# The SSM's state input products ahead of the last latent projection on TensorE

### Which function is being tuned?

```python
h = rms_norm(x, mix_norm)
c_q, c_kv, k_pe, u_ssm, conv_a, conv_g = split(h @ w_in)      # widths 256, 128, 32, 256, 256, 256
# attention
q  = rms_norm(c_q,  q_a_norm)  @ w_uq      # 8 heads of 96
kv = rms_norm(c_kv, kv_a_norm) @ w_ukv     # 8 heads of 64 + 64
q, k = rms_norm(q, q_norm), rms_norm(k, k_norm)   # then rotary, scores, softmax, values
# SSM: 16 groups of 16 channels, 64 complex states each
bu = einsum('blgc,gpc->blgp', u, b_bar)    # state inputs
xs = associative_scan(a, bu)               # x_t = lam_bar * x_(t-1) + bu_t
y  = einsum('blgp,gcp->blgc', xs, c_mat).real + d_skip * u
z = gelu(y);  y_ssm = z * sigmoid(z @ w_glu)
```

### Which lines change?

The state input products become a function that is called inside the loop of latent projections, behind the first half of the last block (`m == 2 and half == 0`); ahead of them all 8 tiles' column sums of the queries' latents are made at once, where before 4 were made there and 4 behind the second half. The last half projection now follows the state inputs.

```diff
+            def step_inputs():
+
+                hi(R_V)
+                for k in range(2):
+                    for r in range(NPAIR):
+                        for h in range(2):
+                            last = pe.matmul(psum[h * S:(h + 1) * S, 4 + 2 * k + r // 4, (r % 4) * P:(r % 4 + 1) * P],
+                                             WT[:, k, r, h * S:(h + 1) * S], U[:, 2 * r + h, :], start=True, stop=True)
+                last.then_inc(hi_filled, 1)
+
             for m, c0 in enumerate((CQ0, CQ0 + P, CKV0)):
                 for half in range(2):
                     project(F_LAT(half, m), half, c0)
                     if m == 2 and half == 0:
                         sums = lo(F_SSQ)
-                        sum_cq(0, NT // 2)
-            sum_cq(NT // 2, NT).then_inc(cq_summed, 1)
-            hi(R_V)
-            for k in range(2):
-                for r in range(NPAIR):
-                    for h in range(2):
-                        last = pe.matmul(psum[h * S:(h + 1) * S, 4 + 2 * k + r // 4, (r % 4) * P:(r % 4 + 1) * P],
-                                         WT[:, k, r, h * S:(h + 1) * S], U[:, 2 * r + h, :], start=True, stop=True)
-            last.then_inc(hi_filled, 1)
+                        sum_cq(0, NT).then_inc(cq_summed, 1)
+                        step_inputs()
 
             pe.wait_ge(lat_squared, 3)
             pe.wait_ge(cq_sums_saved, 1)
```

### Where does the old version spend its time?

One profiled execution on the slowest core, in us unless ns is written; L12 is line 12 of the kernel. 1 busy time (PEld: TensorE's weight loads), 2 busy tenths in 40 slices (PEclk: granted clock), 3 DMA queues, 4 the chain that ended last, 5 costly groups with the idle time before them and its releaser, 6 DMA issues.

```text
span 1164.3 us, 16373 instructions
## 1 busy us (share of the span) xinstructions
PE 1103.8 (95%) x5646; PEld 796.9 (68%) x5646; DVE 967.4 (83%) x1235; ACT 732.8 (63%) x882; POOL 488.1 (42%) x357
## 2 busy tenths in 40 slices
PE   5999999899998899998899999999999999999996
PEld 3457465766676677878776777666677766666885
DVE  5999989866666736477999999999999999999994
ACT  6521227765465543223578888888888888888872
POOL 4222012379971000112325776666676654333313
PEclk9999999999999999999899999999999999999999
DMA  8300010000006012236989999999999999999983
GB/s 272 124 1 1 1 20 10 1 1 2 1 2 253 1 37 64 100 123 241 376 292 386 391 397 394 388 388 391 396 401 401 389 386 385 387 412 398 398 284 74
DMA packets 39344, 261.06 MB, mean 224 GB/s; under 512 B 14791, under 2 KB 15539, under 8 KB 25466
## 3 DMA queue, kind: packets, MB, share of 16 engines
q1 hardware_dynamic: 30698, 243.03, 52.5%
q0 software_dynamic: 8592, 17.33, 6.1%
HBM read 248.59 MB, written 22.68 MB: 233 GB/s over the span
## 4 chain that ended last, share of the span: by engine, by line
PE 70%; DVE 13%; DMA 6%; ACT 5%; issue 5%; POOLq 0%; SPq 0%; POOL 0%; DVEq 0%; ACTq 0%
PE psum L2483 18%; PE psum L2065 8%; PE psum L2548 8%; PE psum L2386 6%; DMA w<-in_w 5%; PE psum L2274 4%; PE psum L2502 4%; DVE arena L1252 3%; PE psum L2304 3%; PE psum L2118 3%; ACT w_high L1144 2%; PE psum L2524 2%; PE psum L2531 2%; PE psum L2292 2%; PE psum L2473 2%
## 5 line engine op out<-in xcount | busy, mean ns | idle before, releaser
L1822 DVE TENSOR_TENSOR w_rest<-w,w_high 128x2048 fp32r<-128x2048 f32 x136 | 307.2, 2283 | 24.7 <-ACT w_high L1134 21.1
L1134 ACT ACTIVATE w_high<-w 128x2048 fp32r<-128x2048 f32 x136 | 256.6, 1912 | 53.6 <-PE psum L2483 24.9
L714 POOL COPY idx<-arena 128x2 int32 (+1 forms) x34 | 91.6, 2693 | 143.5 <-DMA out<-arena,idx 142.6
L1901 DVE TENSOR_TENSOR w_rest<-w,w_high 128x2048 fp32r<-128x2048 f32 x66 | 147.8, 2278 | 1.3 <-ACT w_high L1144 1.3
L2483 PE MATMUL psum<-w_high,xgT_high 128*128 128x512 f32 x320 | 129.5, 405 | 6.5 <-DVE xgT_rest L1894 6.4
L2483 PE MATMUL psum<-w_rest,xgT_high 128*128 128x512 f32 x320 | 126.6, 396 | 0.0
L2483 PE MATMUL psum<-w_high,xgT_rest 128*128 128x512 f32 x320 | 126.0, 394 | 0.0
L1144 ACT ACTIVATE w_high<-w 128x2048 fp32r<-128x2048 f32 x66 | 122.5, 1906 | 1.7 <-DMA w<-in_w 1.7
L569 POOL TENSOR_SCALAR st<-st 128x1 f32<-128x1 f32 (+1 forms) x21 | 7.3, 347 | 260.2 <-ACTq L1076 84.3
L721 POOL DMA_INDIRECT out<-arena,idx x32 | 90.8, 2837 | 46.7 <-DVE arena L1921 42.7
L708 POOL DMA_INDIRECT arena<-h_scratch,idx x33 | 90.7, 2749 | 28.6 <-POOL idx L705 28.6
(11 more groups left out here) (360 smaller groups left out, 2361.4 us busy)
## 6 DMA issues: line engine op xcount, KB each, us to landing
w<-in_w SPq DMA_DIRECT2D x102, 2048.0 KB, 13.8
arena<-in_x SPq DMA_DIRECT2D x5, 1024.0 KB, 9.2
h_scratch<-arena SPq DMA_DIRECT2D x8, 512.0 KB, 2.6
out<-arena SPq DMA_DIRECT2D x8, 512.0 KB, 3.6
arena<-in_x SPq DMA_DIRECT2D x1, 3072.0 KB, 20.2
arena<-in_w_in SPq DMA_DIRECT2D x1, 2688.0 KB, 11.7
arena<-in_w_in SPq DMA_DIRECT2D x1, 2048.0 KB, 13.9
wout_y_raw<-in_w_out SPq DMA_DIRECT2D x1, 2048.0 KB, 7.9
```

The lines of the kernel that those rows point to most:

```text
L714: pool.tensor_copy(idx[:, 2 + b, :], tabi[:, bass.ds(col, 1), :].rearrange("p a k -> p (a k)")).then_inc(idxs_copied, 1)
L1134: act.activation(w13h[k][:, c, :], w13[b][k][:, c, :], ACT.Copy).then_inc(W13H_READY[k], 1)
L1822: dve.tensor_tensor(w13l[b][k][:, c, :], w13[b][k][:, c, :], w13h[k][:, c, :].bitcast(F32), S_).then_inc(W13_SPLIT[k], 1)
L1901: dve.tensor_tensor(w2l[b][:, c, :], w2s[b][:, c, :], w2h[:, c, :].bitcast(F32), S_).then_inc(w2_split, 1)
```

### What were the times without the change?

| what | us |
|---|---|
| time, median of 3 runs | 1165.17 (1164.87 to 1167.88) |
| the profiled execution's own time | 1166.16 |
| its span | 1164.3 |
| TensorE busy | 1103.8 (95%) |
| VectorE busy | 967.4 (83%) |
| ScalarE busy | 732.8 (63%) |
| GpSimd busy | 488.1 (42%) |
| TensorE at L2153, the state inputs | 164.12 to 167.77 |
| TensorE at L2160, column sums of the keys' and values' latents | from 167.77 |
| TensorE at L2168 and L2172, tiles 1 to 7, without idle | 176.12 to 206.2 |
| VectorE from the first rotation to head 0 | 167.88 to 228.0 |

### Faster or slower?

About level: a run takes 0.46% more time than it did.

| | before | after |
|---|---|---|
| median of 6 runs, us | 1165.22 | 1172.12 |
| lowest and highest run, us | 1164.87, 1169.44 | 1170.55, 1173.48 |
| the profiled execution's own time, us | 1166.16 | 1173.48 |
| its span, us | 1164.3 | 1171.5 |

The ratio after to before is 1.0046, with a 95% interval of 1.0033 to 1.006: the change makes the kernel slower by 4 to 7 us. That is outside the range of the prediction. One run of the kernel before in the slow state (1342.74 us) is left out of the ratios.

A forecast was written before the change was run, and what follows sets the result against it. VectorE's sum of tile 4's squared queries, waiting for ScalarE's square, was taken as the last wait: 2.7 us late against 0.96 us slack, about 1.8 us later. So 1165.2 + 1.8 = 1167.0 us, range 1164.2 to 1169.6.

The forecast's parts named there:

- TensorE's total up to there is unchanged: TensorE through the last latent projection: same total work, so that projection ends near 167.8 us, where the state inputs ended.
- ScalarE's copy and square, no longer covered: Behind the last projection: copy 1.12, square 1.06, read and hand-overs about 0.5 us; TensorE resumes near 170.5, 2.7 us late.
- From there nothing takes the delay back: Query and key products after TensorE resumes follow each other without idle, so the 2.7 us delay stays.
- VectorE starts 3.6 us earlier: VectorE's SSM recurrence: state inputs end near 161 us, so its 3.59 us idle goes, but is spent waiting for squares.
- The square of tile 4's queries had 0.96 us of slack: ScalarE's square ended at 204.07, VectorE's sum started at 205.03; with the square 2.7 us later it starts near 206.9.
- The forecast sum of 1.8 us: End of kernel: VectorE's later sum of tile 4 moves the end out by about 1.8 us, to 1167.0 us.
- The way named to be clearly slower: TensorE's 2.7 us idle passes on whole, attention's first hand-overs add one or two us: about 1169.2 us; slower's chance 0.12.

The follow-up runs named there:

- held scans: The changed kernel with VectorE's two scans held until GpSimd has both latent scales; ratio 1.0035 (1.0019 to 1.005).

### Why was the prediction wrong?

The prediction was 1167.0 us, in a range of 1164.2 to 1169.6; measured were 1172.1 us, against 1165.2 before.

**The main cause.** TensorE's clock fell to half twice, around 156 to 163 and 176 to 180 us, in a place where it had stood at full speed. This makes up 5.0 of the 7.3 us by which TensorE's second tile of query products came late. The delay from the start of the queries' column sums to that tile, in terms of the two profiles:

- Sums and state inputs took 164.24 - 153.78 = 10.46 us, where the same work took 7.12 us at full clock (1.70 and 1.77 for the sums' halves, 3.65 for the state inputs): +3.34.
- The last projection's exposed copy and square, with their hand-overs, put TensorE 2.6 us behind; against this the convolution's transposes no longer waited for VectorE's rotation, which gave back 0.4: +2.2. With the clock kept by fillers and spread sums, the new order showed just this, 24.6 against 22.4 us.
- Tile 0's products took 6.07 us instead of 4.38 at full clock: +1.69.

The sum is 7.2 us, and the same distance went from 22.4 to 29.6. With single-column sums spread between dense products, and dense work in the idle time, the clock stayed at full speed, and the kernel took 1.0016 times the time of before (1.0004 to 1.0028) instead of 1.0046 (1.0033 to 1.006). That the falls are not those of one execution alone is borne out by the mean granted clock over the whole run: 0.985 to 0.987 in all six runs of the changed kernel, and 0.987 to 0.995, with a median of 0.991, in the 53 runs of the kernel before that the experiments were compared with.

Point by point:

- "TensorE's total up to there is unchanged, so the last projection now ends where the state inputs ended, near 167.8." This is the step that failed: the work was unchanged, its time was not. The state inputs ended at 164.2 us, where 161 was forecast, and the projection at about 171.3. The durations were read from rows at full clock and moved into an order that did not hold the clock.
- ScalarE's copy and square, no longer covered, make TensorE resume 2.7 us late. The exposed piece was right: 2.44 us of idle time, 2.6 in all, of which the hand-overs, put at half a microsecond by estimate, are 0.46. TensorE resumed at 173.81 instead of the forecast 170.5 only since the projection was late.
- From there nothing takes the delay back. Not quite: the convolution's transposes, which had waited for VectorE's rotation, gave back 0.4 us, and tile 0's products lost another 1.7 us to the second fall of the clock.
- VectorE starts 3.6 us earlier and spends that as waits for the squares. Right: 3.3 us earlier (164.60 for 167.88), and it waited 0.9 to 2.9 us for one square after the other.
- The square of tile 4's queries had 0.96 us of slack. Right, but for 0.1 us of hand-over that is always there: the square came 7.28 us later, the sum of it 6.43, head 0 6.43.
- The forecast sum of 1.8 us: with the clock at full speed 1.3 us were measured at head 0, the difference being mostly the 0.4 us given back. The ratio was 1.0016 where 1.0015 was forecast; with an interval of 1.0004 to 1.0028 so close a match is luck. That kernel also had fillers and held scans, so it shows the sum's size, not each term.
- The way named to be clearly slower, hand-overs behind the last squares, was not what happened; the clock was not among the ways considered.

Why did the clock fall? The first time, TensorE was busy without a gap; what it did were 32 records of one column each in a row (the queries' column sums). When only this merging was kept and the state inputs stood at their old place, the clock fell at the same place (0.54 in 156 to 160 us), and the last projection took 9.88 us instead of 7.1. When only the merging was undone, it stayed at 1.00 there, and the whole kernel was back at 1.0015. So the merging, which looked like a mere rearrangement, is the costlier half of the change in the profiles: alone it put head 0 3.7 us later, and undoing it gave back 5.1 of 6.4 us, 3.3 from the clock and 1.7 because four sums again filled part of TensorE's wait for ScalarE. The times alone do not rank the halves (ratios 1.0019 for the merging alone, 1.0015 without it, with overlapping intervals). The second time, the sums of the keys' latents stood behind idle time or light work. Before, the state inputs stood directly ahead of them, and the clock held. With the scans held and 20 transposes in the idle time (0.29 us of it left) it still fell; with three products of 512 columns there, which left no idle time, it didn't. So the state inputs had two unpaid jobs at their old place: they covered ScalarE's copy and square, and they kept TensorE's clock up.

The strongest rival was GpSimd: the powers for the latent scales took 3.73 and 2.62 us beside VectorE's scans and the products behind them, 1.68 and 1.65 before, and ScalarE's first scaled copy was 10.5 us late. With the scans held back the powers took 1.68 and 1.64 us, and from the last projection's first product to tile 1 it was 19.17 us as in the changed kernel, to the hundredth, although ScalarE's first scaled copy then started 5.4 us ahead of tile 1. In the changed kernel that wait ended just ahead of TensorE's own (first copy done at 183.03, tile 1 at 183.41): a second cause in waiting, not the one that counted.

What stays open: why the first stretch at half clock lasted about 7 us in some profiles (sums and state inputs 10.5 us) and half that in others (8.9 us) with the same instructions up to there. What it takes to keep the clock up ahead of the keys' sums stays open too: the filler that held it was both denser than the one that didn't and free of the last 0.29 us of idle time. The clock also fell at other places of the kernel, in some profiles and not in others (between 372 and 380 us before, not after), so a fall is not decided by the instructions near it alone. And 0.8 us of the span's 7.2 lie behind head 0 and were not followed; the runs scatter by more than that.

### What carries over to other kernels?

A matrix product's duration belongs to the clock at which it was measured. Before small products are gathered into one run, or dense ones moved away from between them, ask what holds the clock up there; a busy share of 100% is no answer, and here single-column sums did no harm in two groups of 16 records or spread between dense products. When a stage is moved out from behind another engine's work, ask what it was covering, and look for the slack at the first place where both chains meet again: here VectorE had to wait for ScalarE's squares there, so the 3.3 us won on VectorE were worth nothing, and the delay of the other chain came through but for 0.85 us of slack.

### What did the runs show of the hardware?

- TensorE's granted clock fell from 1.00 to 0.50 while the engine was 100% busy: 32 single-column records in a row (3.5 us at full clock) stood at the fall or directly ahead of it in every profile that had them, 5 of 5. The same records in two halves (two profiles), or four at a time between 512-column products (one), brought no fall at that place. In one of the two with halves it fell later, behind the second half, 0.77 us of idle time and 16 more such records.
- Ahead of 16 more such records, the clock did not hold behind 20 transposes of 128 columns in 2.35 us and 0.29 us of idle time. It held behind six 512-column records in 2.74 us, and behind 64 state input records of 128 columns in 3.7 us, both without idle time. Idle time alone did not make it fall: in the kernel before, TensorE stood idle for 1.26 and 1.21 us near 219 and 221 us, and the clock stayed at 1.00. The Trainium skill, "TensorE: Matmul & The Clock Gate", section "Why this matters for your kernels", advises against idle gaps between bursts of products. Here the clock fell behind a gap of 0.29 us, and the first time behind none.
- GpSimd's power on 128 x 8 elements took 1.64 to 1.68 us beside an idle VectorE or its rotation out of PSUM, and 2.62 to 3.73 us beside its scans and the products with both inputs in SBUF behind them. The Trainium skill, "GPSIMD Engine Reference", section "Specifications", says that the SBUF interfaces are shared with VectorE and contended by instructions with two SBUF inputs. These rows agree, as far as VectorE's instruction had begun first. A power that began first was not lengthened: in the kernel before, the second one began at 170.30 us, 0.1 us ahead of such a product, ran beside it and took 1.65 us.
